# Six modulated stages of a two-block model: x turned and scaled in one product, the inverse roots on a diagonal

## What was changed

In the six modulated stages DVE no longer scales x. For each tile of tokens it scales the identity instead, 128x128, by the same inverse roots, into `RD` (in a part of `ROWB` that is free there), and signals `xn0` or `xn1` as before. PE then multiplies each 128x128 chunk of X, as the weights, by RD: that turns the chunk and scales it by token. Where eight transposes of XN stood, eight products of X and RD stand. The 3 matmuls with no use between the tiles are kept, and stand now in ffn00 as well. `trn` still serves the other stages.

```diff
+        RD = ROWB[:, 1, 0:2 * P].rearrange("p (t d) -> p t d", t=TT)
...
+            def scaled_turns(u):
+
+                for t in range(TT):
+                    if t:
+                        stream(1, 3, XTH[:, 0, 0:P], XTH[:, 0, :])
+                    pe.wait_ge(S(f"xn{t}"), u + 1)
+                    for k in range(KD):
+                        ins = mm(PS[:, 4 + k // 2, k % 2 * T + t * P:k % 2 * T + (t + 1) * P],
+                                 X[:, t, k * P:(k + 1) * P], RD[:, t, :], start=True, stop=True)
+                        if t == TT - 1 and k % 2:
+                            ins.then_inc(S("xt_ps"), 1)
+
             def turned_in(r, src):
 
                 stream(4, {"moe": 74 if r.kind == "ffn" else 24, "ffn": 6}.get(r.before.kind, 25),
                        XTH[:, 0, 0:P], XTH[:, 0, :])
-                trn(r.u, src, 0 if r.before.kind == "moe" else 3)
+                if src is X:
+                    trn(r.u, src, 0 if r.before.kind == "moe" else 3)
+                else:
+                    scaled_turns(r.u)
...
                 for t in range(TT):
                     inverse(RSTD[:, t:t + 1], SD[:, t:t + 1], r.name, f"begin{t}")
-                    ts(XN[:, t, :], X[:, t, :], RSTD[:, t:t + 1]).then_inc(S(f"xn{t}"), 1)
+                    ts(RD[:, t, :], ID, RSTD[:, t:t + 1]).then_inc(S(f"xn{t}"), 1)
                 last_turn_out(r.before)
```

## The computation

```
def rms_norm_2(x, g):
    xf = x.astype(jnp.float32)
    y = xf * lax.rsqrt(jnp.mean(xf * xf, axis=-1, keepdims=True) + EPS)
    return (y * g.astype(jnp.float32)).astype(x.dtype)

def modulate(t, sub):
    return rms_norm_2(t, norm_g[layer, sub]) * (1.0 + mod[:, sub, 1]) + mod[:, sub, 0]

h = modulate(x, 0)
x = x + HALF_STEP * (1.0 + mod[:, 0, 2]) * swiglu(h, ffn_w_gate, ffn_w_up, ffn_w_down)
h = modulate(x, 1)
...
```

## Where the time went without the edit

| | |
|---|---|
| runs | 2314.55, 2318.2, 2320.42 us; median 2318.2 |
| profiled execution | 2315.39 us, its span 2313.6 us |
| PE busy | 2226.7 us, 96% of the span |
| weight loads (PEld) | 1979.5 us, 86% |
| DVE busy | 1709.2 us, 74% |
| ACT busy | 1175.7 us, 51% |
| POOL busy | 234.9 us, 10% |
| TensorE's granted clock, mean | 0.987 of full speed |

### Its profile

The page is one execution under the profiler, slowest core; times in us unless marked ns, Lnnn a source line. Parts: engine busy times, 40 slices in busy tenths (PEclk is TensorE's granted clock), DMA queues, the critical chain, the costliest instruction groups (busy, mean ns, idle before and its releaser), DMA issues.

```text
span 2313.6 us, 34341 instructions
## 1 busy us (share of the span) xinstructions
PE 2226.7 (96%) x13999; PEld 1979.5 (86%) x13999; DVE 1709.2 (74%) x2157; ACT 1175.7 (51%) x1404; POOL 234.9 (10%) x183
## 2 busy tenths in 40 slices
PE   7899999999899999999999999999999999989998
PEld 7778888888678888888999997799999998868998
DVE  5667679996667678998777886887787775586555
ACT  3554356784654346785344673433353354534333
POOL 5200311312000311310000020000000020000000
PEclk9899999999999999999999999999999999999999
DMA  9128779994028779996886433488778843306552
GB/s 250 65 97 331 249 262 323 364 361 177 37 97 320 254 257 332 362 365 211 299 273 232 152 110 110 157 298 287 247 248 275 271 165 128 110 0 231 183 180 72
DMA packets 241453, 505.60 MB, mean 219 GB/s; under 512 B 10383, under 2 KB 104529, under 8 KB 241296
## 3 DMA queue, kind: packets, MB, share of 16 engines
q1 hardware_dynamic: 216144, 417.84, 51.8%
q10 hardware_dynamic: 21600, 77.09, 9.3%
q0 software_dynamic: 3552, 8.47, 1.5%
HBM read 502.31 MB, written 1.05 MB: 218 GB/s over the span
## 4 chain that ended last, share of the span: by engine, by line
PE 61%; DVE 9%; ACT 2%; issue 1%; DMA 0%; DVEq 0%; ACTq 0%
PE PS L1144 22%; PE PS L1161 10%; PE PS L977 6%; PE PS L1253 6%; PE PS L921 3%; PE PS L1352 2%; DVE WGL L2425 2%; PE PS L1372 2%; PE PS L1262 2%; PE PS L1416 1%; DVE AR L2428 1%; PE PS L1448 1%; PE PS L1632 1%; DVE AR L2425 1%; PE PS L869 1%
## 5 line engine op out<-in xcount | busy, mean ns | idle before, releaser
L2425 DVE TENSOR_TENSOR WGL<-ring,WGH 128x2048 fp32r<-128x2048 f32 (+1 forms) x291 | 602.7, 2079 | 223.4 <-ACT WGH L1853 112.7
L1144 PE MATMUL PS<-XTB,WGH 128*128 128x256 f32 x2816 | 510.6, 283 | 0.0
L1144 PEld LDWEIGHTS PS<-XTB,WGH 128*128 128x128 f32 x2816 | 444.2, 192 | 7.1 <-DVE XTB L2425 0.7
L1144 PE MATMUL PS<-XTB,WGL 128*128 128x256 f32 x1408 | 398.4, 283 | 0.0
L1144 PEld LDWEIGHTS PS<-XTB,WGL 128*128 128x128 f32 x1408 | 269.9, 192 | 0.0
L2020 ACT ACTIVATE WGH<-ring 128x2048 fp32r<-128x2048 f32 x96 | 183.4, 1914 | 101.0 <-PE PS L1253 39.6
L1853 ACT ACTIVATE WGH<-ring 128x1024 fp32r<-128x1024 f32 (+2 forms) x107 | 145.1, 1361 | 173.6 <-PE PS L977 59.6
L2425 DVE TENSOR_TENSOR WDL<-ring,WDH 128x1024 fp32r<-128x1024 f32 (+1 forms) x128 | 207.3, 1619 | 23.4 <-ACT WDH L2020 23.3
L2064 ACT ACTIVATE XN<-PS 128x256 f32<-128x256 f32 x88 | 33.8, 384 | 361.9 <-PE PS L1144 361.9
L977 PE MATMUL PS<-XTB,WGH 128*128 128x256 f32 x1024 | 189.1, 286 | 3.6 <-DVE WGL L2425 3.6
L2036 ACT ACTIVATE WGH<-ring 128x2048 fp32r<-128x2048 f32 x88 | 168.6, 1916 | 31.9 <-DVE FA L2428 19.9
(11 more groups left out here) (536 smaller groups left out, 4550.3 us busy)
## 6 DMA issues: line engine op xcount, KB each, us to landing
FA<-in_ada_w ACTq DMA_DIRECT2D x144, 512.0 KB, 6.2
ring<-in_moe_w_up SPq DMA_DIRECT2D x64, 1024.0 KB, 7.0
ring<-in_moe_w_gate SPq DMA_DIRECT2D x64, 1024.0 KB, 7.7
ring<-in_moe_w_down SPq DMA_DIRECT2D x64, 1024.0 KB, 7.7
ring<-in_ffn_w_gate SPq DMA_DIRECT2D x44, 1024.0 KB, 5.5
ring<-in_ffn_w_up SPq DMA_DIRECT2D x44, 1024.0 KB, 10.2
ring<-in_ffn_w_down SPq DMA_DIRECT2D x44, 1024.0 KB, 7.4
ring<-in_hyb_w_in SPq DMA_DIRECT2D x10, 1152.0 KB, 6.7
```

The lines of the kernel that those rows point to most:

```text
L1144: ins = mm(PS[:, 4 + b, m * T:(m + 1) * T], w_[:, b, w], x_[:, k, :], start=k == 0 and q == 0 and (m == 0 or j > 0), stop=k == KD - 1 and ...
L2425: return V.tensor_tensor(out_, x_, y_, op)
```

## A guess before measuring

PE was taken to bound the kernel, busy 96% of the span and without idle through the ffn stages. Longer turns less DVE's gain and vanished waits gave +6.47 us: 2318.2 + 6.5 = 2324.7 us, range 2319 to 2330.

## Measured

The edit hardly moved the run time (+0.36%).

The kernel after was timed seven times: 2321.88 to 2328.52 us, median 2327.05. Beside runs of the kernel before, the ratio is 1.0036, with a 95% interval from 1.0027 to 1.0045: slower by 6.3 to 10.4 us of 2318. The forecast was 2324.7 us, a ratio of 1.0028, in a range from 2319 to 2330. A second set of nine runs of the same kernel gave 1.0028, from 1.0013 to 1.0043, so the two intervals share 1.0027 to 1.0043. The forecast's 0.28% stood just inside "the same" by a line at 0.3%; 0.36 and 0.28% lie on either side of that line, and both intervals leave out no change at all. The profiled execution took 2328.52 us, with a span of 2326.7. Of seven runs of the kernel before that stand beside these, one took 4404.20 us and is left out of the ratio.

A forecast was written before the change was run, and what follows sets the result against it.

The forecast's parts named there:

- The price of a product: PE's turns: eight products take 1.79 us against 0.86 for eight transposes, so a stage grows by 1.86 us.
- DVE's share: First turn of each stage: signal 0.47 us earlier, capped by PE's idle; gains 0.47, 0.44, 0.47, 0.19, 0.20, 0.47.
- The sum: Six beginnings: ffn00 +0.78, hyb +1.24, ffn01 and ffn11 +1.17 each, ffn10 +1.67, mlstm +0.44; together +6.47 us.
- The wait that vanished: First products of ffn00, ffn01, ffn11: PE's 0.22 us wait for a late part of x would go.
- these waits vanish: Behind the turn: PE's waits go, as parts of x come later by less than PE does; 1.05 us in ffn00.
- The size of the waits: mlstm: PE waited 0.19 us ahead of its first products and 1.03 more within the 48.
- If PE still waits for x behind the turn: Sign of being wrong: PE would still wait for x behind the turn; no size given.
- ffn00 and not mlstm that grows least: Sign by stage lengths: ffn10 would grow most, +1.67 us, and mlstm least, +0.44.
- The delay isn't taken up in hyb or mlstm: Rival: the delay is absorbed in hyb and mlstm, 1.24 + 0.44 go, +4.8 remains, 2323.0 us; 12%.
- The products don't hide: Rival: products cost no more than transposes and six times 0.47 are given back, 2315.4 us; 8%.
- four passes: Rival: in PE's turns a product costs four transposes, giving +26.3 us, 2344.5 us; 3%.
- The clock's rival: Rival: the clock falls once more in mlstm, up to 2.6 us lost, +9.1 in all, 2327.3 us; 14%.

The follow-up runs named there:

- wide_product: Against kernel after: DVE scales x as before the change, PE turns it by products with the identity, streams kept; ratio 1.0045 to kernel before.
- diag_turned: Against kernel after: roots still scaled onto the diagonal, but PE turns X by transposes with the identity, leaving the roots out; ratio 0.9999 to kernel before.
- before_fourth: Kernel before, unchanged, profiled again for one execution; 2317.12 us.
- after_again: Kernel after, unchanged, run again; ratio 1.0028 to kernel before.
- after_fourth: Kernel after, unchanged, profiled again for one execution; 2320.83 us.
- after_third: Kernel after, unchanged, profiled again for one execution; 2327.76 us.
- the five edits of after: Kernel after with transposes, with scaled x times identity, without between-tile streams, without those and later idle matmuls, or products for tile one only: 0.9999, 1.0045, 1.0027, 1.0014, 1.0014.

## Looking back

### Why the prediction was right

**The price of a product** was the step that carried the sum, and it was right: 1.79 us for eight from the gather, 1.70 to 1.81 in the six stages. It was a reading of the same operation in another place of the trace. The Trainium skill gives in "TensorE: Matmul & The Clock Gate", section Terms, a transpose mode four times faster for float32. The runs here show twice, two matmuls against one of the same length; by the Trainium skill's figure wide_product would have grown by 29 us, an estimate (8.81 and twelve turns by another 1.65), and not by 8.81.

**DVE's share** was right in every stage, to 0.02 us, as diag_turned shows. It rests on the smaller of two numbers, what the signal gains and what PE had been idle for it. Of 5.7 us of DVE's time 2.3 reached PE.

**The sum** came out, 6.47 against 6.38 to 6.41, but two errors cancel in it. In ffn00, ffn01 and ffn11 the growth was 0.12 to 0.17 less than forecast. The wait that vanished had been read from a bracket of PEld, 0.22 us; measured from start to start, before's first 48 products take 6.09 and 6.10 us there and after's 5.76, so 0.33 and 0.34 vanished. In mlstm the growth was 0.85 and not 0.44, and the step that failed is "these waits vanish". PE's timelines there, before and then after:

```profile
1882.86 1.43 PE L877 MATMUL PS<-WGH 128*128 128x256 f32 x10
...
1891.11 1.03 PE L1231 MATMUL PS<-CON,MODG 128*128 128x128 f32 x8
```

```profile
1891.82 1.95 PE L887 MATMUL PS<-ROWB,X 128*128 128x128 f32 x16
...
1895.66 1.44 PE L878 MATMUL PS<-WGH 128*128 128x256 f32 x10
1896.94 0.40 PE L977 MATMUL PS<-XTB,WGH 128*128 128x256 f32 x2
```

- The size of the waits, 0.19 + 1.03 = 1.22 us, was right by luck. The 1.03 was taken from the end of a row (1886.69 + 4.58), which has the pipe's last 0.17 us in it; from start to start the 48 take 6.62 us (1884.48 to 1891.11), 0.86 too many. The 0.19 was taken from a bracket; from start to start the ten matmuls with no use and the wait behind them take 1.62 us before (1882.86 to 1884.48) and 1.28 after (1895.66 to 1896.94), 0.34 less. Together that is 1.20.
- That they vanish, "as the parts of x come later by less than PE does", was not worked out. From the first turn to the restart behind the wait it was 1886.69 - 1880.78 = 5.91 us before and 1898.72 - 1891.82 = 6.90 after: x comes 1.0 us later. PE's own list ahead of its first products grew from 3.70 - 0.34 to 5.12 us, 1.76. So x does come later by less than PE, but only 0.77 of the 1.20 us is swallowed, and 0.44 stays (the 48 take 6.20 us). With that the sum is 1.86 - 0.20 - 0.77 = 0.89. "If PE still waits for x behind the turn" was a sign of being wrong, and here it came; so is it ffn00 and not mlstm that grows least.

Why mlstm and not hyb, where PE's list ahead of the first products is as long (5.16 and 5.12 us after)? DVE splits the second and third part of x in 0.29, 0.42, 0.43 and 0.69 us in hyb, and in 0.49, 0.50, 0.62 and 0.77 in mlstm, where POOL works on AR. DVE's timeline of the kernel after, in hyb and then in mlstm, where the first part's split ahead of POOL's row is still as short as in hyb:

```profile
1280.48 0.29 DVE L2500 CAST XTB<-XT 128x256 fp32r<-128x256 f32 x1
1280.80 0.42 DVE L2441 TENSOR_TENSOR XTB<-XT,XTB 128x256 fp32r<-128x256 f32 x1
1281.17 0.43 DVE L2500 CAST XTB<-XT 128x512 fp32r<-128x512 f32 x1
1281.64 0.69 DVE L2441 TENSOR_TENSOR XTB<-XT,XTB 128x512 fp32r<-128x512 f32 x1
```

```profile
1896.04 8.26 POOL L834 TENSOR_TENSOR AR<-WQKV,CON 128x128 f32<-128x128 f32 x11 [491.96 <-issue]
```

```profile
1895.95 0.42 DVE L2441 TENSOR_TENSOR XTB<-XT,XTB 128x256 fp32r<-128x256 f32 x1
1896.29 0.49 DVE L2500 CAST XTB<-XT 128x256 fp32r<-128x256 f32 x1
1896.82 0.50 DVE L2441 TENSOR_TENSOR XTB<-XT,XTB 128x256 fp32r<-128x256 f32 x1
1897.24 0.62 DVE L2500 CAST XTB<-XT 128x512 fp32r<-128x512 f32 x1
1897.90 0.77 DVE L2441 TENSOR_TENSOR XTB<-XT,XTB 128x512 fp32r<-128x512 f32 x1
```

That POOL slows DVE there is what the rows suggest; no run moved POOL's work away.

**The rivals.** The delay isn't taken up in hyb or mlstm: in the four traces of after the shift behind both is as large as ahead of them plus their growth, or larger. The products don't hide, and four passes are not what they cost; DVE's saving alone is 2.29 us, and not the six times 0.47 that this rival was priced at. The clock's rival is half true. In hyb and mlstm the shift changes by up to 1.4 us between executions, in both directions and in before as well (before_fourth: +0.99 and -1.32). In mlstm after_again and after_fourth have +1.4, after and after_third 0.1 to 0.2. Stretches of mlstm in before, then in after_again:

```profile
1990.00:2030.00 40.00, 36.11 (x209) 28.87 (x208) 22.38 (x46) 20.14 (x29) 2.90 (x8) 0.96 0.29 107
2030.00:2060.00 30.00, 26.21 (x133) 19.34 (x133) 21.67 (x57) 12.71 (x21) 0.00 (x0) 0.91 0.00 1
2060.00:2110.00 50.00, 47.17 (x199) 37.56 (x198) 34.06 (x54) 13.69 (x9) 0.00 (x0) 0.95 0.40 134
```

```profile
1990.00:2030.00 40.00, 36.57 (x232) 31.93 (x231) 23.05 (x41) 20.87 (x29) 2.90 (x8) 0.91 0.44 159
2030.00:2060.00 30.00, 27.58 (x144) 20.20 (x144) 21.69 (x57) 12.17 (x22) 0.00 (x0) 0.94 0.00 1
2060.00:2110.00 50.00, 44.03 (x199) 34.94 (x198) 37.42 (x68) 15.61 (x14) 0.00 (x0) 0.97 0.20 72
```

Between 1.2 and 2.4 GHz, the three means put 3.2 + 5.4 + 5 = 13.6 us at the lower level in before and 7.2 + 3.6 + 3 = 13.8 in after_again: as much of it, at other places. The same work, from behind mlstm's first 48 products to PE's last row ahead of ffn11, takes 219.35 us in before and 220.78 in after_again at a mean of 0.969 in both.

**What stays open.** Ahead of ffn00 the four traces of after lie at +5.92, +3.89, +5.33 and -2.44 us, a mean of 3.2; those of before at 0, -1.15, +2.25 and +1.95, a mean of 0.8. Each edit with the diagonal has a trace above +2.6 there, and none without it is above +2.25. The code is the same and one trace of after is earliest of all, so eight traces with such a spread don't tell 2.4 us from chance. But the seven latest of all fourteen have the diagonal, and that speaks for a cost of these kernels ahead of ffn00 which no run explains; that later code or its transfers shift where the clock falls is not excluded. The measured ratio of after, 6.3 to 10.4 us, and of its repeat, 3.0 to 10.0, hold the 6.4 of the beginnings; what the medians show beyond it is not settled. The ratios of the five edits of after lie 1 to 2 us above what their beginnings add up to as well, wide_product without the diagonal among them; each interval holds that sum.

### What to carry to other kernels

Before work moves from an engine that isn't the bound to one that is, ask what the move gives back at the wait that is really ended by it: here 5.7 us of DVE's time were worth 2.3, and the products in place of the transposes cost 8.8. Find the new operation's price where the same kernel already runs that operation, and read it from start to start: a row's end has the pipe's last instruction in it, and a bracket starts only behind that end. And a wait behind a delayed engine need not vanish where the awaited work is itself hung on that engine: here it went in four stages, and in mlstm 0.44 of 1.20 us stayed. Work out by how much each of the two moves.

### What the runs showed that was not expected

A float32 128x128 product is two matmuls of a transpose's length, 3.57 us for 16 at two places with another moving operand. Code that no edit touched was run through in times that differ by up to 9.5 us of 1070 between executions (shifts from -2.44 to +7.02 ahead of ffn00), more than the change itself, while the six beginnings repeat to 0.03 us from execution to execution of the changed kernel. So a profiled pair can show 13 us of difference where 6.4 belong to the edit, and matching one engine's instructions between two traces separates them where a pair of spans can't.
